# A hybrid encoder block on one core: more seven-product chunks in the down projection, weight mixing on GpSimd

## The edit

Three of the four segments get 6 pair chunks and 2 plain ones in each group of 8 (before: 4 and 4); the last segment keeps 4 and 4 in its first group and plain chunks in its second. In all there are 40 pair chunks (before: 28). The sums of weight tiles move from VectorE to GpSimd: four 128 x 512 tensor_tensor instructions per pair chunk, into one of two `t_raw` buffers. The mixed weights are rounded and split in three pieces of 128 x 512, each with its own release. Products of only one group are kept, and those of a segment's first group are merged during its second group (before: all 14 merges of a segment came in the next up stage).

```diff
-MIX = [("pair", 0), ("first", 0), ("pair", 1), ("second", 0), ("pair", 2), ("first", 1), ("pair", 3), ("second", 1)]
+MIX = [("pair", 0), ("pair", 1), ("pair", 2), ("first", 0), ("pair", 3), ("pair", 4), ("pair", 5), ("second", 0)]
+LAST_MIX = [("pair", 0), ("first", 0), ("pair", 1), ("second", 0), ("pair", 2), ("first", 1), ("pair", 3), ("second", 1)]
...
+MIXED = 3
...
     # SyncE, load of a chunk
                     if before in PAIR_OF:
-                        sp.wait_ge(sem["t_4"], PAIR_OF[before] + 1)
+                        sp.wait_ge(sem["t_sum"], 4 * PAIR_OF[before] + 4)
...
     # TensorE, pair_chunk
-                pe.wait_ge(sem["t_lo"], p + 1)
+                product(prod["p5"], mixed_act(0), mixed_weight(0), first, last).then_inc(sem["t_used"], 1)
                 if first and g == 0:
                     pe.wait_ge(sem["acc_read"], B_MLP + SEG * (s + 1))
-                product(prod["p7"], mixed_act(2), mixed_weight(0), first, last)
-                product(prod["p5"], mixed_act(0), mixed_weight(1), first, last)
+                product(prod["p7"], mixed_act(2), mixed_weight(1), first, last).then_inc(sem["t_used"], 1)
                 product(prod["p4"], act_of(s, b, 1), mixed_weight(2), first, last).then_inc(sem["t_used"], 1)
...
     # ScalarE
                 if c in PAIR_OF and part == 1:
-                    act.wait_ge(sem["t_2"], PAIR_OF[c] + 1)
+                    act.wait_ge(sem["t_sum"], 4 * PAIR_OF[c] + 2)
                 copy(halves(hi, c, part), raw_half(c, part)).then_inc(sem["hi_ready"], 1)
-                if c in PAIR_OF and part == 1:
-                    act.wait_ge(sem["t_4"], PAIR_OF[c] + 1)
-                    act.wait_ge(sem["t_used"], PAIR_OF[c])
-                    copy(t_hi[:], t_raw[:]).then_inc(sem["t_hi"], 1)
+
+            def mixed_hi(c):
...
+                for k in range(MIXED):
+                    act.wait_ge(sem["t_sum"], 4 * p + (1, 3, 4)[k])
+                    if p:
+                        act.wait_ge(sem["t_used"], MIXED * (p - 1) + k + 1)
+                    copy(t_slot(t_hi, k), t_slot(t_raw_of(p), k)).then_inc(sem["t_hi"], 1)
...
     # VectorE, split_lo
-                if p is not None and part == 0:
-                    dve.wait_ge(raw_landed[raw_of(c)], 16 * landings(c))
-                    if p:
-                        dve.wait_ge(sem["t_lo"], p)
-                    tt(t_of[:, 0:2, :], u[:, 1:3, :], u[:, 2:4, :], ALU.subtract).then_inc(sem["t_31"], 1)
-                    dve.wait_ge(sem["t_31"], p + 1)
-                    tt(u[:, 2, :], u[:, 1, :], t_of[:, 1, :], ALU.subtract).then_inc(sem["t_2"], 1)
-                    dve.wait_ge(sem["t_2"], p + 1)
-                    tt(t_of[:, 2, :], u[:, 0, :], u[:, 2, :], ALU.subtract).then_inc(sem["t_4"], 1)
...
+            def mixed_lo(c):
...
+                for k in range(MIXED):
+                    dve.wait_ge(sem["t_hi"], MIXED * p + k + 1)
+                    tt(t_slot(t_lo, k), t_slot(t_raw_of(p), k), t_slot(t_hi, k).bitcast(F32),
+                       ALU.subtract).then_inc(sem["t_lo"], 1)
...
     # VectorE, down stage
+                    if kind != "quad" and g == 1:
+                        for _ in range((1, 1, 1, 2, 1, 1, 0, 0)[d - HALF_D]):
+                            merge(merges)
...
     # GpSimd, behind all its earlier work
+            for p, c in enumerate(PAIR_CHUNKS):
+                u = raw[raw_of(c)][:].rearrange("p (j f) -> p j f", j=PER_CHUNK)
+                pool.wait_ge(raw_landed[raw_of(c)], 16 * landings(c))
+                t = t_raw_of(p)
+                back = 2 if p < LAST_PAIRS + 1 else 1
+                if p >= back:
+                    pool.wait_ge(sem["t_lo"], MIXED * (p - back) + MIXED)
+                tt(t_slot(t, 0), u[:, 2, :], u[:, 3, :], ALU.subtract).then_inc(sem["t_sum"], 1)
+                pool.wait_ge(sem["t_sum"], 4 * p + 1)
+                tt(u[:, 2, :], u[:, 1, :], t_slot(t, 0), ALU.subtract).then_inc(sem["t_sum"], 1)
+                pool.wait_ge(sem["t_sum"], 4 * p + 2)
+                tt(t_slot(t, 1), u[:, 2, :], u[:, 3, :], ALU.subtract).then_inc(sem["t_sum"], 1)
+                tt(t_slot(t, 2), u[:, 0, :], u[:, 2, :], ALU.subtract).then_inc(sem["t_sum"], 1)
```

More of the change, by code:

```diff
@@ L52 @@
 RAWS_MLP = 3
-PAIRS = 4
-QUADS = 2
-PLAIN = QUADS * PER_CHUNK
-MIX = [("pair", 0), ("first", 0), ("pair", 1), ("second", 0), ("pair", 2), ("first", 1), ("pair", 3), ("second", 1)]
+MIX = [("pair", 0), ("pair", 1), ("pair", 2), ("first", 0), ("pair", 3), ("pair", 4), ("pair", 5), ("second", 0)]
+LAST_MIX = [("pair", 0), ("first", 0), ("pair", 1), ("second", 0), ("pair", 2), ("first", 1), ("pair", 3), ("second", 1)]
 TAIL_MIX = [("quad", q) for _ in range(2) for q in range(SEG // PER_CHUNK)]
-assert HALF_D == len(MIX) == len(TAIL_MIX)
+assert HALF_D == len(MIX) == len(LAST_MIX) == len(TAIL_MIX)
 def down_mix(s):
-    return MIX + (MIX if s < SEGS - 1 else TAIL_MIX)
+    return MIX + MIX if s < SEGS - 1 else LAST_MIX + TAIL_MIX
+PAIRS_OF = [sum(kind == "pair" for kind, _ in down_mix(s)[:HALF_D]) for s in range(SEGS)]
+PLAIN_OF = [SEG - 2 * n for n in PAIRS_OF]
+QUADS_OF = [n // PER_CHUNK for n in PLAIN_OF]
+PAIRS_BY = [sum(PAIRS_OF[:s]) for s in range(SEGS + 1)]
+PAIRS, PLAIN = max(PAIRS_OF), min(PLAIN_OF)
 MIXES = 2 * SEGS - 1
@@ L70 @@
 PAIR_OF = {c: i for i, c in enumerate(PAIR_CHUNKS)}
-READ_ORDER = ("p2", "p6", "p1", "p7", "p5", "p4", "p3")
+LAST_PAIRS = len(PAIR_CHUNKS) - PAIRS_OF[-1]
+READ_ORDER = ("p2", "p6", "p1", "p5", "p7", "p4", "p3")
 STEPS = 7
+MIXED = 3
 WO_ORDER = [*range(HEADS - 1), *range(HEADS, 2 * HEADS), HEADS - 1]
@@ L109 @@
 x_back wo_res ht_ps ht gfin m_hi m_lo h_sq h_ss h_ss_ps h_sd h_rstd
-up_r up_sq up_hi up_lo s_sum s_hi s_lo t_31 t_2 t_4 t_hi t_lo t_used p_read p8_read merged
+up_r up_sq up_hi up_lo s_sum s_hi s_lo t_sum t_hi t_lo t_used p_read p8_read merged
 dn_ps dn_h fin_ss fin_g fin_pre fin_sd fin_rstd fin_act fin_dve stored
@@ L237, in hymba_block @@
         act_w = place("act_w", [PAIRS, 2, 5 * P], F32R)
-        t_raw = place("t_raw", [3 * GROUP])
-        kept_at = here[0]
-        kept = [place("kept0", [7, GROUP]), place("kept1", [5, GROUP])]
+        act_end = here[0]
+        t_raw = [place(f"t_raw{i}", [MIXED * GROUP]) for i in range(2)]
+        kept = place("kept", [6, GROUP])
         assert here[0] <= res_at
-        here[0] = kept_at + 7 * GROUP * 4
-        act_x = place("act_x", [PAIRS, 2 * FRAMES], F32R)
+        here[0] = hid_at
+        last_p = place("last_p", [PLAIN_OF[-1] + PAIRS_OF[-1], 2 * FRAMES], F32R)
+        last_w = place("last_w", [PAIRS_OF[-1], 2, 5 * P], F32R)
+        act_x = place("act_x", [PAIRS_OF[-1], 2 * FRAMES], F32R)
+        assert here[0] <= act_end + MIXED * GROUP * 4
         here[0] = at + RAWS_MLP * W * 4
-        t_hi = place("t_hi", [3 * GROUP], F32R)
-        kept_p5 = place("kept_p5", [GROUP])
+        t_hi = place("t_hi", [MIXED * GROUP], F32R)
         assert here[0] <= at + RAWS * W * 4
         here[0] = consts_at + K_DIST * 4
-        t_lo = place("t_lo", [3 * GROUP], F32R)
+        t_lo = place("t_lo", [MIXED * GROUP], F32R)
         kept_p4 = place("kept_p4", [GROUP])
@@ L300, in gain, with kept_of, plain_act, mixed_of @@
             return gains[:, bass.ds(col, 1)]
-        def kept_of(g, name):
+        def kept_of(name):
             n = KEPT[name]
-            if g == 1 and n > 4:
-                return (kept_p5, kept_p4)[n - 5][:]
-            return kept[g][:, n, :]
+            return kept[:, n, :] if n < 6 else kept_p4[:]
+        def plain_act(s, n):
+            return (last_p if s == SEGS - 1 else act_p)[:, n, :]
+        def mixed_of(s, i):
+            return (last_w if s == SEGS - 1 else act_w)[:, i, :, :]
+        def t_raw_of(p):
+            return t_raw[p % 2 if p < LAST_PAIRS else 1]
+        def t_slot(t, k):
+            return t[:, k * GROUP:(k + 1) * GROUP]
         def raw_of(c):
@@ L695, in act_of @@
             def act_of(s, n, t):
-                if n < PLAIN:
-                    tile = act_p[:, n, :]
+                plain = PLAIN_OF[s]
+                i = (n - plain) // 2
+                if n < plain:
+                    tile = plain_act(s, n)
                 elif s == SEGS - 1 and n % 2 == 0:
-                    tile = act_x[:, (n - PLAIN) // 2, :]
+                    tile = act_x[:, i, :]
                 elif n % 2:
-                    tile = act_p[:, PLAIN + (n - PLAIN) // 2, :]
+                    tile = plain_act(s, plain + i)
                 else:
                     assert t == 0
-                    i = (n - PLAIN) // 2
-                    return act_w[:, i, 0, 0:P], act_w[:, i, 1, 0:P]
+                    return mixed_of(s, i)[:, 0, 0:P], mixed_of(s, i)[:, 1, 0:P]
                 return tile[:, t * P:t * P + P], tile[:, FRAMES + t * P:FRAMES + t * P + P]
@@ L718, in pair_chunk, with mixed_weight @@
             def pair_chunk(s, g, i, c):
-                mix, first, last = 2 * s + g, i == 0, i == PAIRS - 1
```

(132 more changed lines are left out.)

## The program it belongs to

```python
m = rmsnorm(h, norm_mlp_g[l])
h = h + jnp.square(jax.nn.relu(m @ w_up[l])) @ w_down[l]
return rmsnorm(h[:, CHUNK:CHUNK + S], final_norm_g)
```

## Where the time went without the edit

| what | value |
|---|---|
| time, median of 3 runs | 1114.76 us (1114.6 to 1114.81) |
| the profiled execution: its time, its span | 1114.61 us, 1112.7 us |
| TensorE (PE) busy | 1095.6 us (98%), 6136 matmuls |
| VectorE (DVE) busy | 882.9 us (79%) |
| ScalarE (ACT) busy | 673.1 us (60%) |
| GpSimd (POOL) busy | 66.6 us (6%), none of it in the MLP |
| granted TensorE clock, mean | 0.998 |
| chain that ended last | PE 96% of the span |
| DVE `lo<-raw,hi` 128x1024 | x379, 1219 ns each |
| DVE `t_raw<-raw` (two shapes) | x56, 955 ns mean |
| DVE `t_lo<-t_raw,t_hi` 128x1536 | x28, 1752 ns each |
| ACT `t_hi<-t_raw` 128x1536 | x28, 1473 ns each |
| DVE scalar_tensor_tensor `r<-z,rstd` 128x256, L1672, in the MLP | x48, 425 ns each |

### One profiled run, no edit

One profiled execution on the slowest core, in us unless ns is written; L12 is line 12 of the kernel. 1 busy time (PEld: TensorE's weight loads), 2 busy tenths in 40 slices (PEclk: granted clock), 3 DMA queues, 4 the chain that ended last, 5 costly groups with the idle time before them and its releaser, 6 DMA issues.

```text
span 1112.7 us, 15799 instructions
## 1 busy us (share of the span) xinstructions
PE 1095.6 (98%) x6136; PEld 953.7 (86%) x6136; DVE 882.9 (79%) x1222; ACT 673.1 (60%) x1012; POOL 66.6 (6%) x78
## 2 busy tenths in 40 slices
PE   7999999999999999999999999999999999999997
PEld 7899999999878888888888888888888888888885
DVE  6986868777787666679877979887879896888965
ACT  8665666666656656566665556665556656556644
POOL 0001111111114330000000000000000000000000
PEclk9999999999999999999999999999999999999999
DMA  9644444443356545555664555665555655555751
GB/s 364 217 152 151 154 150 152 152 142 140 137 189 201 183 147 189 190 189 189 196 231 178 189 190 188 204 214 189 189 189 177 230 198 191 188 189 190 254 200 76
DMA packets 29592, 206.89 MB, mean 186 GB/s; under 512 B 3408, under 2 KB 3664, under 8 KB 5200
## 3 DMA queue, kind: packets, MB, share of 16 engines
q1 hardware_dynamic: 29232, 205.59, 53.3%
q10 hardware_dynamic: 288, 0.31, 0.1%
HBM read 203.79 MB, written 2.10 MB: 185 GB/s over the span
## 4 chain that ended last, share of the span: by engine, by line
PE 96%; ACT 1%; DVE 1%; DMA 1%; issue 0%; SPq 0%; POOL 0%; DVEq 0%; POOLq 0%
PE acc L392 66%; PE ps_kn L392 7%; PE ps_v L392 6%; PE ps_x L392 5%; PE ps_qn L392 4%; PE ps_qr L392 4%; PE ps_y L392 4%; DMA x_in<-x_all 1%; ACT xs L862 0%; DVE lo L1187 0%; ACT hi L818 0%; PE ps_qn L685 0%; PE ps_kn L557 0%; PE ps_y L585 0%; PE ps_qr L685 0%
## 5 line engine op out<-in xcount | busy, mean ns | idle before, releaser
L392 PE MATMUL acc<-xs,hi 128*128 128x512 f32 (+1 forms) x1952 | 586.9, 363 | 0.0
L1187 DVE TENSOR_TENSOR lo<-raw,hi 128x1024 fp32r<-128x1024 f32 (+1 forms) x379 | 459.4, 1219 | 119.9 <-ACT hi L818 115.8
L818 ACT ACTIVATE hi<-raw 128x1024 fp32r<-128x1024 f32 (+1 forms) x379 | 397.8, 1051 | 191.6 <-PE acc L392 94.6
L392 PE MATMUL acc<-xs,lo 128*128 128x256 f32 (+1 forms) x1648 | 454.9, 284 | 6.9 <-DVE xs L1220 6.8
L392 PEld LDWEIGHTS acc<-xs,hi 128*128 128x128 f32 x1952 | 346.0, 190 | 51.9
L392 PEld LDWEIGHTS acc<-xs,lo 128*128 128x128 f32 x1648 | 311.9, 189 | 14.1 <-issue 6.7
L818 ACT ACTIVATE half_b<-acc 128x256 f32<-128x256 f32 x100 | 38.3, 383 | 139.4 <-PE acc L392 139.3
L392 PE MATMUL acc<-hid,hi 128*128 128x512 f32 x256 | 91.8, 399 | 0.0
L392 PE MATMUL ps_kn<-hi,act_p 128*128 128x512 f32 x192 | 74.9, 390 | 0.0
L392 PE MATMUL acc<-hid,lo 128*128 128x256 f32 x256 | 69.5, 281 | 1.1 <-DVE hid L1187 1.1
L392 PEld LDWEIGHTS acc<-hid,hi 128*128 128x128 f32 x256 | 48.1, 188 | 9.8
(11 more groups left out here) (317 smaller groups left out, 1405.4 us busy)
## 6 DMA issues: line engine op xcount, KB each, us to landing
raw<-w_up SPq DMA_DIRECT2D x64, 1024.0 KB, 4.8
raw<-w_down SPq DMA_DIRECT2D x64, 1024.0 KB, 4.9
raw<-w_in SPq DMA_DIRECT2D x42, 1024.0 KB, 4.9
raw<-w_o SPq DMA_DIRECT2D x16, 1024.0 KB, 5.0
h_res<-x_frames SPq DMA_DIRECT2D x1, 2048.0 KB, 8.4
x_in<-x_all SPq DMA_DIRECT2D x3, 544.0 KB, 7.6
consts<-consts_in SPq DMA_DIRECT2D x1, 1218.5 KB, 9.9
raw<-w_in SPq DMA_DIRECT2D x2, 512.0 KB, 9.2
```

The costliest lines, as they stand in the source:

```text
L392: return pe.matmul(o, l, m, start=start, stop=stop)
L818: return act.activation(o, i, ACT.Copy)
L1187: return dve.tensor_tensor(o, a, b, op)
```

## Expected

TensorE alone would give 1106.6 us, but VectorE and GpSimd taking turns were expected to bound the down stages: 108 us a segment against 82, three segments losing about 78 us, the last a few; 1192 us forecast, between 1145 and 1235.

## On the chip

New time over old: 1.1078, so slower.

The changed kernel took 1234.44 us (median of 4 runs, 1232.08 to 1237.45) against 1114.68 us for the kernel before on the same chip: a ratio of 1.1078, 95% interval 1.1064 to 1.1091. It is 119.8 us slower.

A forecast was written before the change was run, and what follows sets the result against it.

The forecast's parts named there:

- Turn-taking: Down stage: GpSimd's sums and VectorE's operations seem to take turns, 512 columns of GpSimd keeping VectorE off for 1.1 us.
- The sum of a segment's down stage: VectorE needs 67 us plus 48 x 1.1 = 53 us of GpSimd, less some 12 us hidden: 108 us against 82 before.
- That VectorE, without the sums, would fit into the new group: Down stage: a group with its merges costs VectorE some 31 to 36 us, within the new group of 39.4 us.
- The gain from fewer products: Down stage: 12 further pair chunks each drop three matmuls, so TensorE needs 36 x 0.227 = 8.2 us less.

## Afterwards

### Why the prediction was right, and where it was off

The main cause of the 119.8 us: GpSimd's weight sums and VectorE's splits (the instructions that form `lo` and `t_lo`) take turns, so the work that was moved off VectorE came back to it as waiting. With the sums left out from the third pair chunk on, the changed kernel took 1130.06 us, with them 1234.44 us: 104 us hang on GpSimd forming them. When GpSimd wrote the same places for as long, without reading, the time was 1158.80 us, and VectorE's `lo` stayed at 1222 ns; so at least 1234.4 - 1158.8 = 76 us of it come from the reading, and at most 29 us from GpSimd's own pace (its four writes took a little longer than four undisturbed sums of 1.29 us). Unrelated sums on GpSimd, for which nothing waited, made even the kernel before 62 us slower. With the sums back on VectorE the new pattern took 1174.72 us: that is already 60 us more than before, as VectorE's records then fill 96.6 us of a down stage (the 16 down chunks of a segment) of 101.0 us; on GpSimd the same sums cost another 60 us instead of winning these back.

- **Turn-taking, read from a few overlaps in earlier stages: right, at a price somewhat too high.** The prediction put 1.1 us on VectorE for each sum of 512 columns. Measured in segment 1, up and down stage together: VectorE's records came to 178.1 us with the sums and to 138.0 us without, with the same number of instructions but one; 40 us for 48 sums, 0.83 us each. The Trainium skill has this as a rule (SBUF — State Buffer, section Who interferes with whom): a VectorE instruction with two SBUF inputs contends with a GpSimd instruction that reads SBUF, not with one that only writes it. By that rule, reading sums must draw out `lo` and writes must not; the runs agree: over the MLP the mean `lo` took 1478 ns in the changed kernel and 1222 ns beside writes.
- **The sum of a segment's down stage, 67 us of VectorE's own work + 53 of turns - 12 hidden = 108 us, was too small; measured 120.1 us.** VectorE's records are 105.5 us of it, with 91 instructions against 84 (68.6 us) in the same stage without sums. The seven more had slid in from the up stage and are worth 5.5 us, by their lengths in the run without sums. So, as an estimate, 74.1 us were its own work, 31.4 us turns (put at 53 - 12 = 41), and in 120.1 - 105.5 = 14.6 us VectorE paused. This third term was missing; the prediction took VectorE to be busy throughout. It is not: ScalarE waited 15.4 us for GpSimd's second sum, without which it can't round the chunk's second half, and VectorE waited 14.1 us for ScalarE. A chain over three engines costs its latency, not only the busiest engine's time.
- **That VectorE, without the sums, would fit into the new group: wrong as a step, though its load was right.** Without sums VectorE needed only 68.6 us of a stage and the stage still took 85.2 us instead of the 82.2 us of before. The pieces of the mixed weights of the next chunk were queued behind a split that waits until TensorE is through with the present one. With the pieces put first beside plain chunks the stage took 80.1 us and the kernel 16.5 us less. The forecast counted busy time and did not follow the order of the queues.
- **The gain from fewer products, 8.2 us or 2.7 us a stage, was nearly right:** 82.2 - 80.1 = 2.1 us, in the one arrangement where TensorE had no pause, that without sums and with the pieces first.
- **The time, 1192 us forecast, came out 42 us higher, 0.6 us inside the upper end of the range, 1235 us.** One of the four runs, 1237.45 us, lay outside, so that the range held is partly luck. Three down stages of 120.1 instead of 108 us are 36 us of the 42. The high price of a turn made up for some of what was missing: with 0.83 us a sum, and the 8.6 us of turns that fell into the up stage, the same sum gives some 98 us a stage. How much of the 14.6 us of pauses comes from the order of the pieces, how much from waiting for GpSimd's result, and how much from TensorE's lower clock in that stage (0.90) was not parted with the sums in place.

### What to carry to other kernels

An operation given to another engine is only off the first one if the two do not meet elsewhere: look in the trace for one place where both run and compare their durations there with those when each is alone. Here 160 sums on VectorE brought its records to 948.0 us (with all but the first eight left out 855.6 us), and on GpSimd to 977.9 us, so moving them away cost VectorE more than doing them, and the kernel was 1174.72 us with them on VectorE against 1234.44 us. And when work is cut into pieces for a tight deadline, put them in each queue ahead of the instruction that waits for the end of the present chunk.

### What the runs showed of the hardware

- A one-column subtraction on GpSimd took 0.19 us when VectorE was idle and 1.04 to 1.06 us among VectorE's `lo`: being small does not help against waiting for the turn.
- A sum of 512 columns took GpSimd 1.29 us alone, VectorE 0.69 us. The Trainium skill (GPSIMD Engine Reference, section Performance versus the Vector engine) gives GpSimd 1.96 times VectorE's time for a longer float32 add; the trace agrees, 1.29 / 0.69 = 1.9.
- TensorE's granted clock averaged 0.90 in the changed down stage: behind a wait of 3.56 us (other short pauses had gone before) some eight of its matmuls began 0.42 to 0.43 us apart, at the lower level of 1.2 GHz, and then 0.23 us again. From 732.1 to 735.1 us the granted clock was 0.50. The 350 matmuls of that stage have 94.4 us of records, against 80.1 us in the same stage at a granted clock of 1.00 (without sums, pieces first), in part because records overlap less beside pauses. What the lower clock cost by itself was not isolated.
